# A hybrid decoder layer on one core: the last norm's statistics on ScalarE, and products of ones ahead of the first expert

**Profiler page.** One profiled execution on the slowest core, in us unless ns is written; L12 is line 12 of the kernel. 1 busy time (PEld: TensorE's weight loads), 2 busy tenths in 40 slices (PEclk: granted clock), 3 DMA queues, 4 the chain that ended last, 5 costly groups with the idle time before them and its releaser, 6 DMA issues.

```text
span 1169.2 us, 16215 instructions
## 1 busy us (share of the span) xinstructions
PE 1107.1 (95%) x6020; PEld 886.8 (76%) x6020; DVE 841.0 (72%) x988; ACT 581.9 (50%) x523; POOL 263.1 (22%) x185
## 2 busy tenths in 40 slices
PE   8999999999999999994999999999999999999970
PEld 7999998889888888863677777777777777777750
DVE  1699999500025728575799998888898888888857
ACT  2322211111115661003677778778777787787740
POOL 2453520000000015001032331332322323323200
PEclk8999999999998999995999999999999999999995
DMA  7468723235424440327799999999999999999824
GB/s 262 151 261 316 273 106 120 99 131 177 136 82 157 167 150 1 113 84 308 266 358 375 366 378 357 355 359 361 352 364 367 359 358 357 362 358 367 315 43 152
DMA packets 40481, 293.06 MB, mean 251 GB/s; under 512 B 10944, under 2 KB 14656, under 8 KB 24830
## 3 DMA queue, kind: packets, MB, share of 16 engines
q1 hardware_dynamic: 26173, 262.53, 59.4%
q0 software_dynamic: 10720, 25.98, 7.6%
q10 hardware_dynamic: 3552, 4.06, 1.1%
HBM read 286.83 MB, written 41.12 MB: 280 GB/s over the span
## 4 chain that ended last, share of the span: by engine, by line
PE 92%; DVE 4%; DMA 2%; issue 1%; ACT 0%; POOLq 0%; SPq 0%; DVEq 0%
PE ps L603 10%; PE ps L950 10%; PE ps L952 10%; PE ps L951 10%; PE ps L974 5%; PE ps L976 5%; PE ps L975 5%; PE ps L558 4%; PE ps L556 4%; PE ps L557 4%; PE ps L821 3%; PE ps L933 2%; PE ps L786 2%; PE ps L675 2%; PE ps L867 2%; PE ps L869 2%
## 5 line engine op out<-in xcount | busy, mean ns | idle before, releaser
L1675 DVE TENSOR_TENSOR region_b_split<-region_b,z_split 128x2048 fp32r<-128x2048 f32 x96 | 216.9, 2287 | 25.7 <-ACT z_split L1203 25.6
L1675 DVE TENSOR_TENSOR region_a_split<-region_a,z_split 128x2048 fp32r<-128x2048 f32 x96 | 216.7, 2286 | 23.2 <-ACT z_split L1203 23.1
L950 PE MATMUL ps<-z_split,scratch_split 128*96 128x512 f32 x512 | 206.2, 403 | 1.9 <-DVE scratch_split L1680 1.9
L952 PE MATMUL ps<-z_split,scratch_split 128*96 128x512 f32 x512 | 201.6, 394 | 0.0
L1203 ACT CAST z_split<-region_a 128x2048 fp32r<-128x2048 f32 x96 | 179.9, 1909 | 0.0
L1203 ACT CAST z_split<-region_b 128x2048 fp32r<-128x2048 f32 x94 | 176.2, 1908 | 2.0 <-PE ps L952 2.0
L1343 DVE SCALAR_TENSOR_TENSOR z_conv_gates<-scratch,column_vectors,z_conv_gates 128x512 f32<-128x512 f32 x240 | 142.8, 674 | 0.0
L603 PE MATMUL ps<-x_columns,region_b 128*128 128x272 f32 x512 | 129.4, 400 | 0.0
L558 PE MATMUL ps<-z_split,region_b_split 128*128 128x272 f32 x384 | 111.2, 290 | 0.0
L556 PE MATMUL ps<-z_split,region_b_split 128*128 128x272 f32 x384 | 110.8, 288 | 0.0
L952 PEld LDWEIGHTS ps<-z_split,scratch_split 128*96 128x96 f32 x512 | 83.0, 162 | 36.4
(11 more groups left out here) (260 smaller groups left out, 1778.7 us busy)
## 6 DMA issues: line engine op xcount, KB each, us to landing
region_b<-in_w_expert_gate SPq DMA_DIRECT2D x16, 2048.0 KB, 12.7
region_a<-in_w_expert_up SPq DMA_DIRECT2D x16, 2048.0 KB, 13.0
region_a<-in_w_expert_gate SPq DMA_DIRECT2D x16, 2048.0 KB, 12.7
region_a<-in_w_expert_down SPq DMA_DIRECT2D x16, 2048.0 KB, 12.6
region_b<-in_w_expert_up SPq DMA_DIRECT2D x16, 2048.0 KB, 13.5
region_b<-in_w_expert_down SPq DMA_DIRECT2D x16, 2048.0 KB, 12.5
region_b<-in_w_in_pairs SPq DMA_DIRECT2D x20, 1024.0 KB, 4.8
region_b<-in_cache_tiles POOLq DMA_DIRECT2D x16, 768.0 KB, 4.9
```

The source lines that it names most:

```text
L950: pe.matmul(out, xh[:, k, :], hi[:, k, :], start=k == 0, stop=False)
L952: last = pe.matmul(out, xl[:, k, :], hi[:, k, :], start=False, stop=k == KD - 1)
L1675: ve.tensor_tensor(low_part[place][:, part], raw[place][:, part], high_part[high or w][:, part].bitcast(F32), ALU.subtract).then_inc(low_s ...
```

**Old kernel.**

- median of 3 runs: 1170.38 us (1165.73 to 1170.91)
- profiled execution, own time: 1171.49 us
- its span: 1169.2 us
- busy: TensorE, VectorE, ScalarE, GpSimd: 1107.1, 841.0, 581.9, 263.1 us
- chain that ended last: PE, DVE, DMA: 92%, 4%, 2%
- product of the gates' list (L927): 539.97 to 543.79 us
- first expert's first product (L950): 554.38 us
- last product of the kernel (L1006) ends: 1134.81 us
- last norm, first statistics to last result: 1145.16 to 1166.88 us

**Reference program.**

```python
def layer_norm(x, g, b):
    mu = jnp.mean(xf, -1, keepdims=True)
    var = jnp.mean(jnp.square(xf - mu), -1, keepdims=True)
    return ((xf - mu) * lax.rsqrt(var + LN_EPS) * g + b).astype(x.dtype)
...
    h = layer_norm(DN_ALPHA * x + y, ln1_g, ln1_b)
    return layer_norm(DN_ALPHA * h + hierarchical_moe(h, ...), ln2_g, ln2_b)
...
    # hierarchical_moe, for the rows of each expert e:
    return (jax.nn.silu(xb @ w_eg[e]) * (xb @ w_eu[e])) @ w_ed[e]
```

**Patch.** Tile 0 of the last norm is computed as before. For tiles 1 to 4 ScalarE sums the rows (Identity with an accumulator), scales the sum to the negative mean, and squares the centred rows with an accumulator; VectorE turns the sum of squares into the variance plus epsilon and goes on as before. The passes' full-width results go to columns that are not used again. On TensorE, twelve products of a matrix of ones with itself (128 x 128 weights, 512 columns, bf16) are put between the gates' list and the first `columns`, and eight between `columns` and the first expert. Nothing reads their result.

```diff
+        unused_rows = z2[:, 0:D]
+        fin_sum, fin_mean, fin_squares = ([z2[:, D + 8 * t + q:D + 8 * t + q + 1] for t in range(NTT)] for q in range(3))
...
+            def keep_running(n):
+                for i in range(n):
+                    pe.matmul(ps[:, 5, :].rearrange("p (a b) -> p a b", b=P), onesb, onesb.unsqueeze(1).broadcast_to([P, 4, P]), start=True, stop=True)
             pe.wait_ge(idx_set, 1)
+            keep_running(12)
             columns(0, 0, 1)
+            keep_running(8)
             expert(0, 0, 1, first=True)
...
-            for t, (c0, n) in enumerate(TILES):
+            def last_sums(t):
+                n = TILES[t][1]
+                ac.wait_ge(fin_loaded[t], 16)
+                ac.activation(unused_rows[0:n], fh[t][0:n], ACT.Identity, accum_out=fin_sum[t][0:n]).then_inc(fsum, 1)
+                ac.wait_ge(fsum, 2 * t - 1)
+                ac.activation(fin_mean[t][0:n], fin_sum[t][0:n], ACT.Identity, scale=-1.0 / D).then_inc(fsum, 1)
+                ac.wait_ge(fsum, 2 * t)
+                ac.activation(unused_rows[0:n], fh[t][0:n], ACT.Square, bias=fin_mean[t][0:n], accum_out=fin_squares[t][0:n]).then_inc(fsquares, 1)
+            def last_root(t):
+                n = TILES[t][1]
                 ac.wait_ge(hvar, NTT + t + 1)
                 ac.activation(sd[t % 2][0:n], var_e[t % 2][0:n], ACT.Sqrt).then_inc(hsd, 1)
+            for t in range(NTT):
+                if t >= 1:
+                    last_sums(t)
+                last_root(t)
...
-                statistics(hs, s, n, hvar, EPS / ALPHA ** 2)
-                link(ve.scalar_tensor_tensor(hs, hs, mv[s][0:n, 0:1], g2row[0:n], ALU.subtract, ALU.mult))
+                if t == 0:
+                    statistics(hs, s, n, hvar, EPS / ALPHA ** 2)
+                    link(ve.scalar_tensor_tensor(hs, hs, mv[s][0:n, 0:1], g2row[0:n], ALU.subtract, ALU.mult))
+                else:
+                    ve.wait_ge(fsquares, t)
+                    ve.tensor_scalar(var_e[s][0:n], fin_squares[t][0:n], 1.0 / D, EPS / ALPHA ** 2, ALU.mult, ALU.add).then_inc(hvar, 1)
+                    link(ve.scalar_tensor_tensor(hs, hs, fin_mean[t][0:n], g2row[0:n], ALU.add, ALU.mult))
                 ve.wait_ge(hsd, NTT + t + 1)
                 link(ve.reciprocal(rs[s][0:n], sd[s][0:n]))
                 ve.scalar_tensor_tensor(hs, hs, rs[s][0:n], b2row[0:n], ALU.mult, ALU.add).then_inc(fdone, 1)
```

More of the change, by code:

```diff
@@ L354, in build @@
         rows2_loaded = sem("rows2_loaded")
-        fdone = sem("fdone")
+        fdone, fsum, fsquares = sem("fdone"), sem("fsum"), sem("fsquares")
         xg_zero, y_stored = sem("xg_zero"), sem("y_stored")
```

**Predicted.** VectorE was taken to set the end in the last norm, with ScalarE becoming the tail's pace after the change. The sum was 1170.4 - 3.9 (last norm) - 0.2 (products of ones) = 1166.3 us, range 1162.0 to 1169.8.

**Outcome.**

| | before | after |
|---|---|---|
| median, 10 runs each | 1166.36 us (1165.73 to 1170.91) | 1161.99 us (1159.42 to 1166.71) |
| mean of the same runs | 1167.91 us | 1162.41 us |
| profiled execution, own time | 1171.49 us | 1160.62 us |
| its span | 1169.2 us | 1158.6 us |

A forecast was written before the change was run, and what follows sets the result against it.

The forecast's parts named there:

- the starting point of the sum: Whole kernel before the change: 1170.4 us, from which the forecast gains were subtracted.
- the forecast change: Whole kernel: 3.9 us won in the last norm and 0.2 us by the products of ones, -4.1 us.
- The last norm's gain: Tail of the kernel: four tiles save 4.2 us, a wait gives back 0.3, about 3.9 us won.
- the pace of tiles 1 to 4: Last norm: ScalarE's two passes, accumulator reads, mean, root and signals make 3.3 us a tile in place of 4.34.
- The signals and VectorE's scaling: Last norm, each of tiles 1 to 4: signals between the steps and VectorE's scaling, about 0.45 us.
- The wait ahead of tile 1: Last norm: tile 1's sum starts only after the root of tile 0, which gives back 0.3 us.
- The products of ones: TensorE ahead of the first expert: 1.3 us to win back, likeliest cancelled by a 1.1 us delay; 0.2 us counted.
- The strongest way to slower: Last norm, tiles 1 to 4: Square outside Sqrt's table, two 1.28 us loads each, 10.2 us, 1176.5 us; slower by over 0.5%: 0.06.

**Why the prediction missed the time and came near the change.**

The main cause of the measured outcome is the last norm: moving the statistics of four tiles to ScalarE shortened it, from its first statistics to its last result, from 21.72 to 16.55 us. With that part alone, without the products of ones, the kernel took 1162.14 us and had the ratio of the whole change, 0.9953 (0.9936 to 0.9970).

- **The step that failed: the starting point of the sum.** It began at 1170.4 us, the median of three runs, two of them at 1170.4 and 1170.9 and one at 1165.7. Ten runs gave 1166.36 us, 4.0 less. Counted from 1170.4 the sum gave 1166.3 us with a range from 1162.0, and 1161.99 us was measured, just outside. As far as the traces show, TensorE's clock in the first 380 us is what parts the single times. In seven traces, the two with the clock down in a part of 360 to 380 us (0.83 and 0.74) reached the product of the gates' list at 539.97 and 538.54 us, and the five without at 534.47 to 534.58, by the same instructions. Of the ten times after the change, the five lower ones had a mean granted clock of 0.975 to 0.977, the five upper ones 0.969 to 0.972. The warning ahead of the prediction was in the three times themselves, with 4.7 us between the lowest and the next. The Trainium skill's page "TensorE: Matmul & The Clock Gate", section "What's actually happening", says that the number of products a kernel runs at the low clock varies from run to run. The traces agree: the first 64 products took 17.61 us in one execution and 16.57 in another.

- **That the forecast change came near is in part luck.** It was -4.1 us, and the medians moved by -4.4. But the median before lies in its lower group of times and the median after between its two groups; group against group the kernel became 6.0 and 5.9 us faster, by the means 5.5. The forecast was short by more than 1 us, mostly in the last norm.

- **The last norm's gain was mis-sized: 3.9 us forecast, 5.2 measured.** The forecast had ScalarE set the pace of tiles 1 to 4, at 3.3 us a tile in place of 4.34. It did, but at 3.04. The sum counted a full pass as 1.03 us and the reading of its accumulator as 0.19 on top; in the chain that ended last, the two together are 1.05 us for the sum of the rows and 1.25 us for the squares, 2.30 in place of 2.45, since the reading begins some 0.1 us before its pass is through, and the sum of the rows some 0.1 us before the root ahead of it is. The signals and VectorE's scaling took 0.33 in place of 0.45 us. Four tiles at 0.26 us are 1.0 us. The wait ahead of tile 1 was put at 0.3 us; tile 1's scaling began 4.60 us after tile 0's first statistics (1139.73 to 1144.33), 0.26 us more than a tile took before, and VectorE idled for 0.17 of them. The 0.2 us that are left are the last tile, behind which no other waits: it took 2.82 us in place of 3.04.

- **The products of ones: 0.2 us forecast, and what they give on average stays open.** The forecast had the twelve end before the first expert's rows are gathered, the clock fall again, and the eight run at half speed in front of the first expert, a delay of 1.1 us against 1.3 us to be won. That held in its outline: the twelve ended at 542.6, the clock fell near 544.9, the rows landed at 545.3, and behind the eight the first expert's first product came 0.7 us later than before and its Silu 0.5 us later, both counted from the product of the gates' list. The working had a slip: eight products of 0.43 us from 552.5 end at 555.9 and not at 555.5, a delay of 1.6 us, and with it the term is a loss of 0.3 us. The same instructions, with the last norm left as it was, won 1.0 us in their trace, as the clock rose 3.1 us earlier. A single value was too sharp for a term that depends on where the clock's rise falls. With the products of ones alone the kernel took 1166.11 us, ratio 0.9992 (0.9975 to 1.001).

- **The strongest way to slower did not come.** It had Square outside the table that Sqrt loads, at two loads a tile, 10.2 us in all. In the last norm after the change ScalarE has one table load, 1.28 us from 1131.67, done before the rows were loaded; Identity, Square and Sqrt run without another. For Identity the Trainium skill's page "ScalarE: Activation LUTs", section "Table sets: the hidden batching unit", says so: cheap functions lie in every set.

**What to carry to other kernels.**

When one engine runs a chain of full-width passes over a few tiles at the end of a kernel and another idles beside it, give the idle one the passes that read a tile but do not change it, and predict the new pace from both engines' chains: here they came out 3.04 us a tile on ScalarE's chain and 2.87 us on VectorE, so there is little left to shift between the two. Products that only keep the clock up held it here only where they closed both gaps up to the work that needs it, the one ahead of the first expert's turned rows and the one behind them. With a gap left open the first expert's Silu came 21.35 to 22.01 us after the product of the gates' list in three traces and 20.56 in a fourth, against 21.52 without such products; with twenty-four ahead and eight behind, which closed both, it came at 19.58, in one trace. And look at single times before you start a sum from a median of three: where they fall into groups 4 to 5 us apart, forecast the difference and give the starting point a range of its own.

**What the runs showed that was not expected.**

- The granted clock fell to half in the middle of a stretch in which TensorE was busy all the time by the profile (20.00 of 20 us between 300 and 320, at 0.91), in one of seven traces, and between 360 and 380 in two of seven (busy 19.0 of 20 us). All three falls came during a row of fp32 products only 8 columns wide or within 1.3 us behind it; the same products in the other traces kept 1.00, so the narrow row alone does not decide it, and the cause stays open.
- The twenty products of the gates' list (fp32, 32 columns), 3.8 us in a row, left the clock at 0.50; it rose during the twelve products of ones behind them, in all five traces that have them or the twenty-four.
- ScalarE's square with a per-row bias took 1.15 us for 1024 columns where Identity took 1.04 us, and 32 rows took as long as 128 (1.15 and 1.04 us). No run parts the function from the bias.
